# Seven block products instead of eight for gate and up in three gated blocks

## The diff under test

The three blocks (0,1), (1,0), (1,1) compute gate and up by seven products of blocks. The 1024 inner rows, the 256 columns of a unit and the 512 tokens are each cut in two, and seven products of sums of blocks replace eight; a product has four inner chunks, 256 tokens and 128 outputs, 12 matmuls. The first two pairs of each block stay plain: 9 pairs of 11 change, 27 in all. VectorE makes the gate unit's four sums of weight blocks, in place in the raw slot, GpSimd the up unit's, both one pair ahead. A unit pair is split into high and low in seven batches (1 to 7), batches 5 to 7 of the first such pair of a group within that pair. The sums of token blocks are made once for a block. The loops of the three blocks are unrolled.

The DMA order and the condition of each load (the low parts of the unit before in that slot) are as before, so the load of the next gate unit waits for batch 6.

TensorE, one pair (`s_x` batches, `s_y` evacuations):

```diff
+            def block_product(o, batch, place, hi, lo, start=False):
+                wh, wl = ring_hi(batch), ring_lo(batch)
+                for k in range(4):
...
+                    pe.matmul(o, wh[:, c], hi[:, k, :], start=(start and k == 0), stop=False, skip_group_check=True)
+                    pe.matmul(o, wh[:, c], lo[:, k, :], start=False, stop=False, skip_group_check=True)
+                    mm = pe.matmul(o, wl[:, c], hi[:, k, :], start=False, stop=(k == 3), skip_group_check=True)
+            def seven_products(l, j, g, i):
...
+                block_product(first_bank(0), 1, 0, *b11, start=True).then_inc(s_y_pe, y_pe.one("p1g"))
+                block_product(third_bank(0), 1, 1, *b21, start=True).then_inc(s_y_pe, y_pe.one("p2g"))
...
+                block_product(first_bank(1), 2, 0, *b11, start=True).then_inc(s_y_pe, y_pe.one("p1u"))
+                block_product(third_bank(1), 2, 1, *b21, start=True).then_inc(s_y_pe, y_pe.one("p2u"))
...
+                pe.wait_ge(s_y_dve, y_dve.after("c11g", w))
...
+                block_product(first_bank(0), 3, 0, *t2).then_inc(s_y_pe, y_pe.one("p6g"))
...
+                block_product(other_bank(0), 4, 1, *t1, start=True)
+                pe.wait_ge(s_y_dve, y_dve.after("c11u", w))
+                block_product(first_bank(1), 3, 1, *t2).then_inc(s_y_pe, y_pe.one("p6u"))
+                pe.wait_ge(s_y_act, y_act.after("u2g", w))
...
+                block_product(first_bank(0), 4, 0, *t3).then_inc(s_y_pe, y_pe.one("p7g"))
...
+                block_product(other_bank(1), 5, 1, *t1, start=True)
...
+                block_product(first_bank(1), 5, 0, *t3).then_inc(s_y_pe, y_pe.one("p7u"))
...
+                block_product(first_bank(0), 6, 1, *t4).then_inc(s_y_pe, y_pe.one("p4g"))
...
+                block_product(other_bank(0), 6, 0, *b22).then_inc(chunk_done, 2)
...
+                pe.wait_ge(s_y_act, y_act.after("u3u", w))
+                block_product(first_bank(1), 7, 1, *t4).then_inc(s_y_pe, y_pe.one("p4u"))
...
+                block_product(other_bank(1), 7, 0, *b22).then_inc(chunk_done, 2)
```

ScalarE in one pair (`block_hi` copies a batch to its high part; `ahead(n)` is `block_hi(n)` of the next pair; batches 1 and 2 wait for the raw weights, 3, 5 and 7 for GpSimd's sums):

```diff
+                kept("u1g", 0, 0, "p1g")
...
+                kept("u1u", 1, 2, "p1u")
+                if head:
+                    for batch in range(5, 8):
+                        block_hi(batch, l, j, g, i)
+                ahead(1)
+                kept("u2g", 0, 0, "p6g")
+                ahead(2)
+                kept("u2u", 1, 2, "p6u")
+                kept("u3g", 0, 1, "p7g")
...
+                ahead(3)
+                kept("u3u", 1, 3, "p7u")
+                ahead(4)
...
+                act.activation(ev[:, 0, 2 * QT:3 * QT], first_bank(0), ACT.Silu).then_inc(s_y_act, y_act.one("silu21"))
+                ahead(5)
+                ahead(6)
...
+                ahead(7)
```

VectorE in one pair, and GpSimd (`second_sum`, the same four sums for the up unit, the first of which waits for `lo2`):

```diff
+                first_block("g", ev[:, 0, 0:QT])
+                if not head or g == 0:
+                    hidden_lo(l, j, g, i - 1)
...
+                first_block("u", hid[:, 0:QT])
+                if head:
+                    for batch in range(5, 8):
+                        block_lo(batch, l, j, g, i)
+                lo(1)
+                total("s3g")
+                total("s2g")
+                total("s4g")
+                total("s1g")
+                lo(2)
+                fourth_block("g", ev[:, 0, 3 * QT:4 * QT])
...
+                lo(3)
+                fourth_block("u", hid[:, 3 * QT:4 * QT])
+                lo(4)
+                lo(5)
+                lo(6)
+                second_block("g", ev[:, 0, QT:2 * QT])
...                                      # mul21, mul22
+                second_block("u", hid[:, QT:2 * QT])
...
+                lo(7)
...                                      # mul1
+            for l, j in SEVEN:           # GpSimd
+                for g, n in enumerate(GROUPS):
+                    for i in range(seven_from(l, j, g), n // 2):
+                        for step in ("s3u", "s2u", "s4u", "s1u"):
+                            second_sum(step, l, j, g, i)
```

More of the change, by code:

```diff
@@ L110, in hybrid_two_block_kernel, with seven_from @@
     assert U_END % 2 == 0
+    SEVEN = [(0, 1), (1, 0), (1, 1)]
+    PLAIN_PAIRS = 2
+    def seven_from(l, j, g):
+        if (l, j) not in SEVEN:
+            return GROUPS[g] // 2
+        return PLAIN_PAIRS if g == 0 else 0
+    SEVEN_FIRST = {}
+    n_seven = 0
+    for l, j in SEVEN:
+        for g, n in enumerate(GROUPS):
+            SEVEN_FIRST[l, j, g] = n_seven - seven_from(l, j, g)
+            n_seven += n // 2 - seven_from(l, j, g)
     ctx = ExitStack()
@@ L250, in head_squares, with in_ring, ring_hi, ring_lo @@
             return buf[:, c:c + 2, :].rearrange("p c n -> p (c n)")
+        QT = S // 2
+        t_hi = ar("t_hi", [P, 3, 4, QT], F32R, 0)
+        t_lo = ar("t_lo", [P, 3, 4, QT], F32R, 12)
+        t_raw = ar("t_raw", [P, 3, 4, QT], F32, 12)
+        x_hi = ar("x_hi", [P, 3, UNIT // 2], F32R, 24)
+        x_lo = ar("x_lo", [P, 3, UNIT // 2], F32R, 36)
+        row_pairs = [nt[:, :, :]] + [b.rearrange("p (two n) -> p two n", two=2) for b in (ev[:, 0, :], ev[:, 1, :], hid[:, :])]
+        t1_raw = sq[:, :, :].rearrange("p a (two n) -> p (a two) n", two=2)
+        def in_ring(batch, main, extra):
+            if batch <= 4:
+                return main[:, (batch - 1) // 2, (batch - 1) % 2 * (UNIT // 2):(batch - 1) % 2 * (UNIT // 2) + UNIT // 2]
+            return extra[:, batch - 5, :]
+        def ring_hi(batch):
+            return in_ring(batch, w_hi, x_hi)
+        def ring_lo(batch):
+            return in_ring(batch, w_lo, x_lo)
+        def raw_block(s, n, k):
+            return w_raw[:, s, :].rearrange("p (k n) -> p k n", n=PAN)[:, 4 * k:4 * k + 4, n * P:(n + 1) * P]
+        def batch_raw(batch):
+            if batch <= 2:
+                return w_raw[:, batch - 1, :].rearrange("p (k n) -> p k n", n=PAN)[:, :, 0:P]
+            if batch == 3:
+                return stats[:, :, :].rearrange("p a n -> p (a n)")
+            return w_raw[:, (batch - 4) % 2, (batch - 4) // 2 * (UNIT // 2):((batch - 4) // 2 + 1) * (UNIT // 2)]
+        def batch_out(buf, batch):
+            return buf.rearrange("p (k n) -> p k n", n=P) if batch <= 2 else buf
+        def sum_block(s):
+            return stats[:, s, :].rearrange("p (k n) -> p k n", n=P)
+        def first_bank(s):
+            return po[:, s, 0, 0:QT]
+        def third_bank(s):
+            return pm[:, 2 * s, 0:QT]
+        def other_bank(s):
+            return po[:, s, 1, 0:QT]
         cv = ar("cv", [P, 2, S + 2], F32, 0)
@@ L647, in _, with second_sum @@
                     .then_inc(s_win, win_pool.one(f"pf{g}"))
+            def second_sum(step, l, j, g, i):
+                w = SEVEN_FIRST[l, j, g] + i
+                s, c = 1, "u"
+                if step[:2] == "s3":
+                    pool.wait_ge(s_x_dve, x_dve.after("lo2", w))
+                    out_, a, b, op = raw_block(s, 0, 0), raw_block(s, 0, 0), raw_block(s, 1, 0), ALU.subtract
+                elif step[:2] == "s2":
+                    pool.wait_ge(s_x_pool, x_pool.after("s3" + c, w))
+                    out_, a, b, op = sum_block(s), raw_block(s, 1, 1), raw_block(s, 0, 0), ALU.subtract
+                elif step[:2] == "s4":
+                    pool.wait_ge(s_x_pool, x_pool.after("s2" + c, w))
+                    out_, a, b, op = raw_block(s, 0, 1), raw_block(s, 0, 1), sum_block(s), ALU.subtract
+                else:
+                    pool.wait_ge(s_x_pool, x_pool.after("s3" + c, w))
+                    out_, a, b, op = raw_block(s, 1, 0), raw_block(s, 1, 0), raw_block(s, 1, 1), ALU.add
+                pool.tensor_tensor(out_, a, b, op).then_inc(s_x_pool, x_pool.one(step))
+            for l, j in SEVEN:
+                for g, n in enumerate(GROUPS):
+                    for i in range(seven_from(l, j, g), n // 2):
+                        for step in ("s3u", "s2u", "s4u", "s1u"):
+                            second_sum(step, l, j, g, i)
         @block.tensor
@@ L1044, in ffn @@
                         first_products(u0, name)
-                    with pe.Fori(0 if g else 1, n // 2) as i:
-                        product(0, i * 2 + u0, DK, a_hi, a_lo)
-                        product(1, i * 2 + u0 + 1, DK, a_hi, a_lo)
+                    if (l, j) in SEVEN:
+                        for i in range(1, seven_from(l, j, g)):
+                            product(0, i * 2 + u0, DK, a_hi, a_lo)
+                            product(1, i * 2 + u0 + 1, DK, a_hi, a_lo)
+                        for i in range(seven_from(l, j, g), n // 2):
+                            seven_products(l, j, g, i)
+                    else:
+                        with pe.Fori(0 if g else 1, n // 2) as i:
+                            product(0, i * 2 + u0, DK, a_hi, a_lo)
+                            product(1, i * 2 + u0 + 1, DK, a_hi, a_lo)
                     if name == "00" and g == 2:
@@ L1736, in _, with block_hi @@
             hidden_group(FFG - 1, last=True)
```

(194 more changed lines are left out.)

154 lines of the change are left out of this document (added).

## What the kernel has to compute

```python
def swiglu(h, wg, wu, wd):
    return (jax.nn.silu(h @ wg) * (h @ wu)) @ wd      # wg, wu: 1024 x 2816

for l in range(2):
    h = modulated_norm(x, norm_g[l, 0], sh1, sc1)
    x = x + 0.5 * g1 * swiglu(h, ffn_wg[l, 0], ffn_wu[l, 0], ffn_wd[l, 0])
    ...                                               # mixer
    h = modulated_norm(x, norm_g[l, 2], sh3, sc3)
    x = x + 0.5 * g3 * swiglu(h, ffn_wg[l, 1], ffn_wu[l, 1], ffn_wd[l, 1])
```

## Where the time went without the edit

| what | before |
|---|---|
| device time, median | 2708.33 us |
| span of the profiled execution | 2705.9 us |
| its own time | one of the runs between 2707.94 and 2709.14 us |
| PE busy | 2690.2 us (99%), 13009 matmuls |
| PEld busy | 2258.7 us (83%) |
| DVE busy | 1433.3 us (53%), 1607 instructions |
| ACT busy | 939.5 us (35%), 1179 instructions |
| POOL busy | 71.2 us (3%), 119 instructions |
| granted clock of TensorE, 40 slices | 9 tenths or more in each |
| chain that ended last | PE 99% |

### One profiled run, no edit

One profiled execution on the slowest core, in us unless ns is written; L12 is line 12 of the kernel. 1 busy time (PEld: TensorE's weight loads), 2 busy tenths in 40 slices (PEclk: granted clock), 3 DMA queues, 4 the chain that ended last, 5 costly groups with the idle time before them and its releaser, 6 DMA issues.

```text
span 2705.9 us, 32623 instructions
## 1 busy us (share of the span) xinstructions
PE 2690.2 (99%) x13009; PEld 2258.7 (83%) x13009; DVE 1433.3 (53%) x1607; ACT 939.5 (35%) x1179; POOL 71.2 (3%) x119
## 2 busy tenths in 40 slices
PE   8999999999999999999999999999999999999999
PEld 7888988888888888888878888888888888888887
DVE  7677554686667675657565333363333454533333
ACT  5555532433223422224554222243222332432222
POOL 1000000000000000001300000000000000000000
PEclk9999999999999999999999999999999999999999
DMA  4111222565555465654122322233322222233222
GB/s 142 63 62 62 79 94 94 180 224 206 198 198 178 149 210 201 216 186 129 56 70 87 100 93 93 91 96 99 103 93 93 94 94 95 93 104 97 93 93 78
DMA packets 257887, 323.73 MB, mean 120 GB/s; under 512 B 5766, under 2 KB 248708, under 8 KB 249604
## 3 DMA queue, kind: packets, MB, share of 16 engines
q1 hardware_dynamic: 245904, 245.12, 28.5%
q0 software_dynamic: 9216, 75.50, 7.5%
q10 hardware_dynamic: 2676, 1.84, 0.2%
HBM read 320.34 MB, written 2.10 MB: 119 GB/s over the span
## 4 chain that ended last, share of the span: by engine, by line
PE 99%; ACT 0%; DVE 0%; DMA 0%; issue 0%; ACTq 0%; DVEq 0%
PE po L674 25%; PE po L675 25%; PE po L676 25%; PE po L844 2%; PE pm L874 2%; PE po L846 1%; PE po L845 1%; PE po L743 1%; PE po L745 1%; PE po L758 1%; PE po L777 1%; PE po L791 1%; PE po L786 1%; PE po L836 1%; PE po L837 1%; PE po L838 1%
## 5 line engine op out<-in xcount | busy, mean ns | idle before, releaser
L1964 DVE TENSOR_TENSOR w_lo<-w_raw,w_hi 128x1024 fp32r<-128x1024 f32 x472 | 562.0, 1221 | 447.1 <-ACT w_hi L1344 446.3
L1344 ACT ACTIVATE w_hi<-w_raw 128x1024 fp32r<-128x1024 f32 x470 | 476.7, 1051 | 883.4 <-PE po L676 862.6
L674 PE MATMUL po<-a_hi,w_hi 128*128 128x512 f32 x1840 | 716.2, 389 | 0.0
L676 PE MATMUL po<-a_hi,w_lo 128*128 128x512 f32 x1840 | 715.9, 389 | 0.0
L675 PE MATMUL po<-a_lo,w_hi 128*128 128x512 f32 x1840 | 715.8, 389 | 0.0
L674 PEld LDWEIGHTS po<-a_hi,w_hi 128*128 128x128 f32 x1840 | 345.4, 188 | 71.7
L675 PEld LDWEIGHTS po<-a_lo,w_hi 128*128 128x128 f32 x1840 | 345.4, 188 | 71.6
L676 PEld LDWEIGHTS po<-a_hi,w_lo 128*128 128x128 f32 x1840 | 345.4, 188 | 71.5
L674 PE MATMUL po<-b_hi,w_hi 128*128 128x512 f32 x1008 | 392.7, 390 | 0.0
L676 PE MATMUL po<-b_hi,w_lo 128*128 128x512 f32 x1008 | 392.2, 389 | 0.0
L675 PE MATMUL po<-b_lo,w_hi 128*128 128x512 f32 x1008 | 392.2, 389 | 0.0
(11 more groups left out here) (398 smaller groups left out, 2917.9 us busy)
## 6 DMA issues: line engine op xcount, KB each, us to landing
ada_in<-in_w_ada_dram POOLq DMA_DIRECT2D x64, 1152.0 KB, 5.5
w_raw<-in_ffn_wg_dram SPq DMA_DIRECT2D x44, 1024.0 KB, 5.3
w_raw<-in_ffn_wu_dram SPq DMA_DIRECT2D x44, 1024.0 KB, 5.3
w_raw<-in_w_ff_dram SPq DMA_DIRECT2D x32, 1024.0 KB, 5.7
w_raw<-in_ffn_wd_dram SPq DMA_DIRECT2D x32, 1024.0 KB, 5.1
w_raw<-in_w_in_dram SPq DMA_DIRECT2D x27, 1024.0 KB, 5.1
w_raw<-in_ffn_wd_dram SPq DMA_DIRECT2D x16, 768.0 KB, 4.9
w_raw<-in_w_in_c_dram SPq DMA_DIRECT2D x12, 1024.0 KB, 5.0
```

Source lines behind the costliest of these rows:

```text
L674: pe.matmul(o, wh, hi[:, k, :], start=(k == ks[0]), stop=False)
L676: mm = pe.matmul(o, wl, hi[:, k, :], start=False, stop=(k == ks[-1]))
L1344: act.activation(w_hi[:, s, part], w_raw[:, s, part], ACT.Copy).then_inc(hi_done, 1)
L1964: dve.tensor_tensor(w_lo[:, s, part], w_raw[:, s, part], w_hi[:, s, part].bitcast(F32), ALU.subtract).then_inc(lo_done, 1)
```

## Expected

Only TensorE's path was taken to count, until something else became slower. The terms gave 2708 - 43 + 58 + 14 + 9 = 2746 us, taken as 2742 because small terms were rounded up, range 2695 to 2775.

## Timing with the edit

Slower: a run takes 1.9% more time than it did.

| what | before | after |
|---|---|---|
| device time, median | 2708.14 us | 2760.53 us (2759.7 to 2761.54, 4 runs) |
| ratio | 1 | 1.0193, 95% interval 1.0179 to 1.0208 |
| span of the profiled execution | 2705.9 us | 2757.9 us |
| TensorE busy, matmuls | 2690.2 us, 13009 | 2675.3 us, 14953 |
| mean granted clock | 1.000 | 0.988 |

What follows compares the result with a forecast made beforehand.

Steps and rivals of the forecast that it cites:

- The saving: TensorE in the 27 pairs: 168 matmuls 0.12 us apart take 20.2 us, 1.6 us less a pair, 43 us in all.
- The wait in the first pairs: First seven-product pair of each group: TensorE waits 5 us behind ScalarE's gate weight copy, plus 1.5 us; 58 us over 9.
- the wait for the third batch: First seven-product pairs: the up unit's third batch waits for two GpSimd sums of 1.3 us, costing 1.5 us a pair.
- The middle pairs: Nine middle pairs: VectorE's round with GpSimd's two sums takes about 21.7 us, costing 14 us in all.
- The token sums: Sums of token blocks ahead of the first SiLU cost about 3 us in each block, 9 us in all.
- The fast alternative: Weights land in 3 us, first pairs lose only 3 us, middle pairs nothing: about 2692 us; faster by over 0.2% had 0.17.

## Looking back

### Why the prediction was right about the loss, and what it mis-sized

The prediction was that the block products save TensorE time but that the preparation of the weights costs more, 2742 us in a range of 2695 to 2775. Measured were 2760.53 us against 2708.14.

**The main cause.** In the first seven-product pair of each group ScalarE stands at the copy of the next pair's gate weights until their load has landed, and behind that copy stands the evacuation for which TensorE waits. With the 18 loads of the second pairs left out the kernel took 2707.27 us, 53 us less, which is as much as the whole loss of 52 us; the first pairs fell from 28.40 to 22.65 us. Over undisturbed pairs of 20.16 us the 27 pairs lost 92 us; these 53 are the larger part, and the four sums that GpSimd makes are the next, 20 us. The late load comes from batches 5 to 7 of the first pair being split inside that pair: the gate's slot is free 9.0 us after its start on average, and the load takes 5.4 us to land. The up unit's loads were among the 18; what the gate's alone is worth was not measured.

**The saving: right.** The prediction had 43 us, from matmuls of 256 columns that start 0.12 us apart. Undisturbed pairs took 20.16 us against 21.76 for a pair of the kernel before, which is 43 us over 27 pairs. With all sums on VectorE every middle and last pair took exactly that.

**The wait in the first pairs: right in place and kind, too small.** TensorE's wait for the sixth product's evacuation was put at 5 us and measured 5.9 (7.37 us from the start of the product ahead of the wait to the next one, less 1.44). Batch 6 was done 9.0 us into the pair on average (8.7 in six pairs, 9.4 in the three that are first in their block) and not 8.5, and the evacuation itself, 0.4 us, was left out: TensorE went on at 16.0 us and not near 15. Behind it the prediction had 1.5 us, for ScalarE's third batch that waits for two of GpSimd's sums; the pair lost 2.3 us there, but nearly all of it in the products that follow the wait at half clock (2.2 us), while the wait for the third batch came to 0.1 us. Together 58 us were predicted for the nine first pairs and 74.2 measured. This is the term that was mis-sized.

**The clock: missing in the prediction.** The granted clock fell to half at each of the nine waits, from 2.4 to 1.2 GHz, eight times for 6.8 us and once for 10.2 us; TensorE had idled for 5.4 to 6.5 us when it resumed, and its first product took 2.73 us instead of 1.44. The Trainium skill (TensorE: Matmul & The Clock Gate, section "What's actually happening") says that the gate passes half of the pulses once TensorE has been idle, and the trace agrees. But the omission hardly cost the forecast: with TensorE kept busy through the wait by four extra products the clock stayed at 1.00 and the kernel still took 2761.48 us, since TensorE then waited 1.8 us a pair for the third batch instead, the wait that the prediction had put at 1.5. With all sums on VectorE the same extra products gained 9.8 us (2740.70 to 2730.87). The lost clock and the wait for GpSimd lie side by side, and removing the first uncovers the second.

**The middle pairs: right.** 14 us were predicted, from a round of VectorE's work with GpSimd's two sums in it that takes 21.7 us; the pairs took 21.63 us, which is 13.2 us in all. The named cause held too: with the up unit's sums moved from GpSimd to VectorE these pairs took 20.16 us and the kernel 2740.70, with VectorE busy for 18.38 of 20.2 us. What was not foreseen is that VectorE and GpSimd also slow each other, 0.76 us on a low part, and that the last pairs of the groups, which had no term, lose 0.5 us each, 4.6 us in all.

**The token sums: too large.** They were put at 3 us in each block, 9 us in all. TensorE waited for the low part behind them 0.64 us in each block, 1.9 us in all, and everything outside the 27 pairs comes to 52.4 - 48.9 = 3.5 us. By luck this excess and the missing term for the last pairs nearly cancel. Taking 2742 us where the terms gave 2746 had no such ground: the measured time lay on the other side.

**The fast alternative** of the prediction, weights that land in 3 us and first pairs that lose only 3, did not occur: the load took 5.4 us here where it had taken 5.3 before. Its figure of about 2692 us also leaves out the 9 us of token sums; with them it would have been about 2701.

A new order was no way out. With the first pair's evacuations and SiLUs ahead of the next pair's third batch the first pairs took 20.15 us, but each pair behind them waited 7.1 us, and the kernel took 2766.05 us. That was one order of many, and splitting batches 6 and 7 already during the down product, which would free the slots earlier, was not tried. The two losses together are nearly all there is: a kernel with all sums on VectorE and without those 18 loads took 2679.16 us, 81 us less than the changed kernel. That is 14 us above the 2665 us that the saving alone would give, and 10.7 of them are in the first pairs, where TensorE still waits about 0.8 us for the third batch.

### What to carry to other kernels

A saving on the busiest engine counts only where the others stay ahead of it, and the place to look is the first step of each pipelined group, where work that is normally one step ahead is done inside the step: walk each engine's program order there, with the time at which a buffer comes free plus the load's landing time, and see what stands behind that wait. An engine with spare time may still be the wrong helper: 2.8 us of sums on a busy VectorE were cheaper than the same sums on an idle GpSimd, because the chain had to pass through it. When two delays lie side by side, removing one can gain nothing, as keeping the clock did here, so test them together.

### What the runs showed of the hardware that was not expected

- In waits of TensorE of 5.4 to 6.5 us the granted clock fell to half each time, in stretches of mostly 6.8 us; matmuls of 256 columns then started 0.21 us apart instead of 0.12. With extra products in the wait it did not fall.
- A subtraction of 128x1024 on VectorE took 1.98 us beside a GpSimd sum and 1.22 alone; the GpSimd sum took 2.28 us instead of 1.29.
- A sum of 128x512 took 0.69 us on VectorE and 1.29 us on GpSimd.
